# Laying a head's own-block attention scores over those of the block before by a predicated copy

### Which function is being tuned?

```python
def swa_banded(q, k, v, sinks):
    ...
    kb, vb = with_prev(k), with_prev(v)          # the block before, then the own block: 256 keys
    q_off = jnp.arange(ATTN_BLOCK)[:, None]
    k_off = jnp.arange(2 * ATTN_BLOCK)[None, :] - ATTN_BLOCK
    rel = q_off - k_off
    band = (rel >= 0) & (rel < WINDOW)
    in_seq = (jnp.arange(nb)[:, None, None] > 0) | (k_off[None] >= 0)
    mask = (band[None] & in_seq)[:, None, None]
    o = sink_attend(qb, kb, vb, mask, sinks)
    ...

def sink_attend(q, k, v, mask, sinks):
    s = jnp.einsum('...qkrd,...skd->...krqs', q, k).astype(jnp.float32) * ATTN_SCALE
    s = jnp.where(mask, s, -jnp.inf)
    sink = sinks.astype(jnp.float32).reshape(KV_HEADS, REP, 1, 1)
    m = jnp.maximum(jnp.max(s, axis=-1, keepdims=True), sink)
    p = jnp.exp(s - m)
    p = p / (jnp.sum(p, axis=-1, keepdims=True) + jnp.exp(sink - m))
    return jnp.einsum('...krqs,...skd->...qkrd', p.astype(v.dtype), v)
```

### What does the change do?

The scores of the block before are copied from PSUM to a buffer of 128 columns per head by ScalarE (`act_before`, new), and VectorE lays the own block's scores over them with a predicated copy where k <= q. The scale moves into the exponential and the maximum's comparison with the sinks. The exponential, the maximum and the normalisation then work on 128 columns per head, and TensorE turns one 128x128 block per head. At eviction VectorE splits the turned block into two with 0/1 triangles (four multiplications from PSUM); the evictions of turned scores on ScalarE are gone. In the first tile the buffer is filled with a large negative number in place of the copy.

```diff
-    c[:, C_BAND:C_BAND + P] = np.where(q > r, 0.0, -BIG)
-    c[:, C_BAND + P:C_BAND + 2 * P] = np.where(q <= r, 0.0, -BIG)
+    c[:, C_LOW:C_LOW + P] = q <= r
+    c[:, C_HIGH:C_HIGH + P] = r > q
...
-        s = sb("s", [P, NH, 2 * P])
+        flat_s = sb("s", [P, NH * 2 * P])[:, :]
+        s = flat_s[:, 0:NH * P].rearrange("p (h k) -> p h k", h=NH)
...
+        PAIRS_OUT = ((0, 3), (2, 5), (1, 4), (3, 6))
...
+        def act_before(act, tile):
+
+            for i, (h2, b) in enumerate(PAIRS_OUT):
+                act.wait_ge(scored, 4 * tile + (i + 5))
+                act.activation(s[:, 2 * h2:2 * h2 + 2, :], bank[b][:, :].rearrange("p (a w k) -> p a w k", a=2, w=2)[:, :, 0, :], ACT.Copy).then_inc(before, 1)
...
-                    act.activation(s[:, hh, :], s[:, hh, :], ACT.Exp, bias=top[:, 1, hh:hh + 1], accum_out=top[:, 2, hh:hh + 1])
+                    act.activation(s[:, hh, :], s[:, hh, :], ACT.Exp, scale=SCALE, bias=top[:, 1, hh:hh + 1], accum_out=top[:, 2, hh:hh + 1])
...
-                now(act, "ptm", tile)
-                last(act, "pv", tile)
-                act.activation(pT[:, 0, 0].rearrange("p a b -> p (a b)"), bank[4][:, :], ACT.Copy)
-                act.activation(pT[:, 0, 1].rearrange("p a b -> p (a b)"), bank[2][:, :], ACT.Copy).then_inc(S["pta"], 1)
...
                 act_z(act, tile + 1, n_next)
                 if n_next == P:
+                    act_before(act, tile + 1)
                     act_conv(act, tile + 1)
...
-                for i, (h2, b) in enumerate(((0, 3), (2, 5), (1, 4), (3, 6))):
-                    dve.wait_ge(scored, 4 * tile + (i + 5))
-                    ins = dve.scalar_tensor_tensor(
-                        out=s[:, 2 * h2:2 * h2 + 2, :], in0=bank[b][:, :].rearrange("p (a b) -> p a b", a=2), scalar=SCALE,
-                        in1=mask[:, :, :].rearrange("p a b -> p (a b)").unsqueeze(1).to_broadcast([P, 2, 2 * P]),
-                        op0=ALU.mult, op1=ALU.add)
+                if first:
+                    dve.memset(s[:, :, :], -BIG)
+                    dve.drain()
+                for i, (h2, b) in enumerate(PAIRS_OUT):
+                    if first:
+                        dve.wait_ge(scored, 4 * tile + (i + 5))
+                    else:
+                        dve.wait_ge(before, 4 * tile + (i - 3))
+                        dve.sem_inc(E_["free"], 1)
+                    ins = dve.copy_predicated(s[:, 2 * h2:2 * h2 + 2, :], con[:, C_LOW:C_LOW + P].bitcast(U32).unsqueeze(1).to_broadcast([P, 2, P]),
+                                              bank[b][:, :].rearrange("p (a w k) -> p a w k", a=2, w=2)[:, :, 1, :])
...
-                dve.tensor_tensor(top[:, 0, :], top[:, 0, :], sink[:, :], ALU.max)
+                dve.scalar_tensor_tensor(out=top[:, 0, :], in0=top[:, 0, :], scalar=SCALE, in1=sink[:, :], op0=ALU.mult, op1=ALU.max)
...
-                dve.tensor_copy(pT[:, 1, 0].rearrange("p a b -> p (a b)"), bank[3][:, :])
-                dve.tensor_copy(pT[:, 1, 1].rearrange("p a b -> p (a b)"), bank[7][:, :]).then_inc(S["ptb"], 1)
+                for kv in range(NKV):
+                    for blk, half in enumerate((con[:, C_HIGH:C_HIGH + P], tri)):
+                        ins = dve.tensor_tensor(pT[:, kv, blk], bank[(4, 7)[kv]][:, :].rearrange("p (r q) -> p r q", r=REP),
+                                                half.unsqueeze(1).to_broadcast([P, REP, P]), ALU.mult)
+                ins.then_inc(S["ptb"], 1)
...
-                now(pe, "prob xtk cbm", tile)
+                now(pe, "prob", tile)
                 for kv in range(NKV):
-                    for blk in range(2):
-                        for r in range(REP):
-                            ins = pe.transpose(bank[(4, 2, 3, 7)[kv * 2 + blk]][:, r * P:(r + 1) * P], s[:, kv * REP + r, blk * P:(blk + 1) * P], ident)
+                    for r in range(REP):
+                        ins = pe.transpose(bank[(4, 7)[kv]][:, r * P:(r + 1) * P], s[:, kv * REP + r, :], ident)
...
-                now(pe, "pta ptb vc", tile)
+                now(pe, "ptb vc", tile)
```

More of the change, by code:

```diff
@@ L63 @@
 CREDIT = 2
-C_ID, C_TRI, C_STRICT, C_ONES, C_BAND, C_IOTA, C_CHOICE = 0, 128, 256, 384, 512, 768, 896
+C_ID, C_TRI, C_STRICT, C_ONES, C_LOW, C_HIGH, C_IOTA, C_CHOICE = 0, 128, 256, 384, 512, 640, 768, 896
 C_SLOT = C_CHOICE + 2 * (TILES + 1)
@@ L163, in layer_kernel @@
         eps = sb("eps", [P, 16])
-        mask = sb("mask", [P, 2, P])
         x = [sb(f"x{u}", [P, D]) for u in range(2)]
@@ L226, in layer_kernel @@
         q_blk = sb("q_blk", [P, DEC, NKV, REP])
-        flat_s = s[:, :, :].rearrange("p a b -> p (a b)")
         ps = flat_s[0:NH, 0:DEC * P].rearrange("p (b s) -> p b s", b=DEC)
@@ L307, in layer_kernel @@
         for name in ("ssq xs xm xT tapa tapc projq projk projz proja projc qe qkv vc rawa dtp dl dta z rawc cumm cum ecd qsq qs qkr qkt qkc "
-                     "se smax pexp prob ptm pta ptb pv at convd xcs xtm xtk xdt xde xd rmin rexpd cbm md ydm yf "
+                     "se smax pexp prob ptm ptb pv at convd xcs xtm xtk xdt xde xd rmin rexpd cbm md ydm yf "
                      "stm std ysq ys yg ytm gt conva woa wob hra hres hsq hs td ttm tt lgm sel gex rsel rankm rankd").split():
@@ L327, in layer_kernel @@
         scored = sem("scored")
+        before = sem("before")
         cum_moved = sem("cum_moved")
@@ L709, in _ @@
         def _(act):
-            credit(act, "ssq tapa tapc qe qkv vc dl z rawa rawc ecd pexp pta at xcs xtk rexpd ysq hsq tt gex")
+            credit(act, "ssq tapa tapc qe qkv vc dl z rawa rawc ecd pexp at xcs xtk rexpd ysq hsq tt gex")
             act.sem_inc(mix_out, 16)
@@ L1049, in _ @@
             dve.memset(q_blk[:, :, :, :], 0.0)
-            dve.memset(mask[:, 0, :], -BIG)
             dve.memset(lg[:, :], -BIG)
@@ L1096, in _ @@
             dve.wait_ge(con_in, 16)
-            dve.tensor_copy(mask[:, 1, :], con[:, C_BAND + P:C_BAND + 2 * P])
             dve.tensor_copy(rank[:, TILES], con[:, C_RANK:C_RANK + 2])
@@ L1102, in dve_tile @@
             def dve_tile(tile, u, n_next, x_need, spilled, first=False):
-                for i, (h2, b) in enumerate(((0, 3), (2, 5), (1, 4), (3, 6))):
-                    dve.wait_ge(scored, 4 * tile + (i + 5))
-                    ins = dve.scalar_tensor_tensor(
-                        out=s[:, 2 * h2:2 * h2 + 2, :], in0=bank[b][:, :].rearrange("p (a b) -> p a b", a=2), scalar=SCALE,
-                        in1=mask[:, :, :].rearrange("p a b -> p (a b)").unsqueeze(1).to_broadcast([P, 2, 2 * P]),
-                        op0=ALU.mult, op1=ALU.add)
+                if first:
[9 more added lines that the diff above has]
+                                              bank[b][:, :].rearrange("p (a w k) -> p a w k", a=2, w=2)[:, :, 1, :])
                 ins.then_inc(S["se"], 1)
                 dve.drain()
-                if first:
-                    dve.tensor_copy(mask[:, 0, :], con[:, C_BAND:C_BAND + P])
                 dve.tensor_reduce(top[:, 0, :], s[:, :, :], AX.X, ALU.max)
                 dve.drain()
-                dve.tensor_tensor(top[:, 0, :], top[:, 0, :], sink[:, :], ALU.max)
+                dve.scalar_tensor_tensor(out=top[:, 0, :], in0=top[:, 0, :], scalar=SCALE, in1=sink[:, :], op0=ALU.mult, op1=ALU.max)
                 dve.drain()
```

### Where does the old version spend its time?

The page is one execution under the profiler, slowest core; times in us unless marked ns, Lnnn a source line. Parts: engine busy times, 40 slices in busy tenths (PEclk is TensorE's granted clock), DMA queues, the critical chain, the costliest instruction groups (busy, mean ns, idle before and its releaser), DMA issues.

```text
span 799.6 us, 13073 instructions
## 1 busy us (share of the span) xinstructions
PE 739.9 (93%) x4340; PEld 539.2 (67%) x4340; DVE 495.4 (62%) x1217; ACT 273.1 (34%) x653; POOL 248.7 (31%) x301
## 2 busy tenths in 40 slices
PE   5999999999999999999999999976997979897795
PEld 2958586877768585866565553546886767676683
DVE  1679889797978798896745774653443434343343
ACT  1453553635454544535432321211221212121121
POOL 0243342423433433422000331003543434343422
PEclk9999999999999999999999999986999999899898
DMA  9900303030111822031597886113998979798832
GB/s 309 357 28 1 108 1 108 1 108 0 69 38 37 227 87 56 0 109 61 189 307 252 298 257 248 55 56 105 294 309 280 287 255 283 248 290 255 248 80 38
DMA packets 58876, 126.72 MB, mean 158 GB/s; under 512 B 15940, under 2 KB 28260, under 8 KB 58684
## 3 DMA queue, kind: packets, MB, share of 16 engines
q1 hardware_dynamic: 47284, 99.92, 37.1%
q0 software_dynamic: 9216, 17.85, 9.6%
q10 hardware_dynamic: 2336, 8.46, 2.7%
HBM read 109.86 MB, written 33.16 MB: 179 GB/s over the span
## 4 chain that ended last, share of the span: by engine, by line
PE 39%; DMA 16%; issue 15%; DVE 15%; POOL 5%; DVEq 4%; POOLq 3%; ACT 2%; SPq 1%; ACTq 0%
DMA w_arena<-in_w_down 15%; PE bank L1778 10%; PE bank L2104 9%; DVE cv L1074 6%; PE bank L2110 4%; PE bank L1760 3%; PE bank L1720 3%; PE bank L1711 3%; POOL rstd L1530 2%; POOLq L1573 2%; POOLq L1529 1%; DVEq L931 1%; DVEq L1072 1%; PE bank L1802 1%; POOL cv L1574 1%
## 5 line engine op out<-in xcount | busy, mean ns | idle before, releaser
L2104 PEld LDWEIGHTS bank<-w_arena 128*128 128x128 f32 x992 | 127.2, 210 | 45.3 <-issue 37.0
L2104 PE MATMUL bank<-w_arena 128*128 128x128 f32 x992 | 129.8, 294 | 26.0 <-DMA w_arena<-in_w_down 25.0
L1778 PE MATMUL bank<-w_out_sb,mix_back 128*128 128x512 f32 x256 | 116.8, 600 | 0.0
L1468 DVE TENSOR_TENSOR w_arena<-w_arena,bank 128x128 f32<-128x128 f32 x32 | 9.2, 288 | 136.9 <-ACT w_arena L866 136.9
L1778 PEld LDWEIGHTS bank<-w_out_sb,mix_back 128*128 128x128 f32 x256 | 46.3, 190 | 50.3 <-issue 50.1
L1720 PE MATMUL bank<-w_arena,tT 128*128 128x512 f32 (+1 forms) x192 | 73.4, 537 | 1.4 <-DMA w_arena<-in_w_in 1.4
L1720 PE MATMUL bank<-w_arena,xT 128*128 128x512 f32 (+1 forms) x192 | 71.6, 526 | 0.0
L1074 DVE SCALAR_TENSOR_TENSOR cv<-raw,par,cv 128x128 f32<-128x128 f32 x192 | 68.9, 420 | 2.4
L2110 PE MATMUL bank<-w_arena 128*128 128x512 f32 x124 | 60.4, 610 | 0.7 <-DVE w_arena L1468 0.7
L1528 POOL TENSOR_TENSOR stat<-stat,eps 128x1 f32<-128x1 f32 (+4 forms) x35 | 9.6, 275 | 162.4 <-ACT junk L671 89.4
L1760 PEld LDWEIGHTS bank<-xT,w_arena 128*128 128x128 f32 x512 | 58.4, 192 | 0.5
(11 more groups left out here) (316 smaller groups left out, 1221.8 us busy)
## 6 DMA issues: line engine op xcount, KB each, us to landing
w_arena<-in_w_gate SPq DMA_DIRECT2D x31, 512.0 KB, 5.3
w_arena<-in_w_up SPq DMA_DIRECT2D x31, 512.0 KB, 9.3
w_arena<-in_w_down SPq DMA_DIRECT2D x31, 512.0 KB, 22.4
x<-in_x_prompt SPq DMA_DIRECT2D x16, 512.0 KB, 5.5
w_arena<-in_w_in SPq DMA_DIRECT2D x3, 2048.0 KB, 14.1
mix_back<-in_x_prompt_by_channel SPq DMA_DIRECT2D x8, 512.0 KB, 3.9
cum_rows<-cum_dram SPq DMA_DIRECT2D x8, 512.0 KB, 4.5
mix_dram<-mix SPq DMA_DIRECT2D x8, 512.0 KB, 5.3
```

What stands on the lines that cost most here:

```text
L1778: ins = pe.matmul(bank[out_bank(i, c)][:, :], mix_back[tile % 2][:, k, :], w_out[:, k, 512 * c:512 * c + 512], start=k == 0, stop=k == KC - 1)
L2104: ins = pe.matmul(out[:, a * P:(a + 1) * P], gu[:, a, k, :], xgT[w % 2][:, k, :], start=k == 0, stop=k == KC - 1)
```

### How long did it take before?

| | |
|---|---|
| time, median of 3 runs | 801.75 us (800.38 to 803.02) |
| span of the profiled execution | 799.6 us |
| TensorE matmul busy | 739.9 us, 93% |
| VectorE busy | 495.4 us, 62% |
| ScalarE busy | 273.1 us, 34% |
| GpSimd busy | 248.7 us, 31% |

### Faster or slower?

New time over old: 0.993, so faster.

| | before | changed |
|---|---|---|
| time, median | 801.75 us (5 runs, 800.05 to 803.02) | 795.88 us (5 runs, 793.87 to 799.98) |
| span of the profiled execution | 799.6 us | 798.1 us |
| ratio to before | | 0.993, 95% interval 0.9906 to 0.9955 |

The kernel became 0.7% faster, 5.9 us by the medians. Measured a second time beside the kernel before, it took 794.35 us against 802.65 us, a ratio of 0.9897 (0.987 to 0.9923). Ratios and intervals are taken over all executions and differ by up to 0.2% from the quotient of the two medians beside them. The profiled execution, of 799.98 us, was the slowest of its five; part of what it lost is found under the experiments.

The account below looks back on a forecast made before the run. TensorE's matmul stream was taken to limit the loop over eight tiles, with VectorE close behind. Savings of 7.6 + 1.8 - 0.8 = 8.6 us, nearly all passed on, gave 793.5 us, between 788.5 and 800.

Parts of the forecast that it names:

- Half of the transposes go, 0.95 us per tile, 7.6 us in all: TensorE, loop over eight tiles: 16 probability transpose records in 1.9 us per tile become 8, saving 7.6 us.
- The waits for the decay, 1.8 us, go too: TensorE's wait for the masked decay, 1.8 us over four tiles, disappears because VectorE's savings lie before the decay product.
- 0.1 us of stall per tile for the masked evictions: VectorE's four masked evictions add about 1.3 us before the next keys, fitting 1.6 us of slack; 0.8 us stall allowed.
- ScalarE's four added copies stand in time that it spends waiting: In the tile loop, ScalarE's four new copies fall in its waiting time.
- The sum: Loop gain: 7.6 us transposes plus 1.8 us decay wait minus 0.8 us stall, 8.6 us, nearly all passed on.
- 3.5 us saved on VectorE before the decay, so the wait goes: VectorE's score eviction, maximum and normalisation on half the columns save an estimated 3.5 us before the decay product.
- The rival that was named: Masked halves take twice the copy's time, keys about 4 us later, TensorE stalls 2.4 us per tile; near 811 us (slower: 0.08).

### Why was the prediction right?

The cause of the gain is that TensorE has eight 128x128 transposes less per tile in a loop that its stream of matmuls limits, together with VectorE delivering the scan's masked decay (the product that TensorE multiplies right after the transposes) early enough for that. Eight transposes are worth 0.87 us of a tile's period, the time from one tile's scores to the next's. With the transposes put back alone the kernel took 800.83 us (0.9999 of before), with the transposes taken away alone 802.56 us (0.9989); with both parts it took 795.88 us (0.993) and, measured again, 794.35 us (0.9897). Neither part is worth anything that the time shows without the other. In the traces the seven periods between the eight tiles took 308.23 us before, 306.25 with the transposes put back, 310.36 with the transposes alone taken away, and 300.64 with both parts: the transposes were worth 5.6 us with the rest of the change in place, and cost 2.1 us without it.

- *Half of the transposes go, 0.95 us per tile, 7.6 us in all.* Right in kind, a little large. The period without stalls falls from 43.75 to 42.88 us, 0.87 us per tile, 7.0 us over eight. The 1.9 us that was halved for the forecast holds the end of the group's last matmul, which lies under the next group: in a tile without a stall that group starts 1.75 us after the sixteen transposes and 0.87 us after the eight.
- *The waits for the decay, 1.8 us, go too.* They did: the seven periods before hold 2.0 us above seven times 43.75, those after 0.5 us above seven times 42.88, so 1.5 us were won.
- *0.1 us of stall per tile for the masked evictions.* The masked evictions took what was forecast, 683 ns each against 692 for the copy, and the slack of the next tile's keys went from 1.6 to 0.2 us, close to the forecast of 0.3. TensorE's weight loads wait 0.3 us per tile for the evictions, but the shortest periods are just the transposes shorter, so the 0.8 us taken off for this was not lost.
- *ScalarE's four added copies stand in time that it spends waiting.* They did: in the third tile they were done 0.9 us before VectorE came to lay the own block's scores over them.
- *The sum.* Seven periods and the eighth tile's transposes give 7.6 + 0.9 = 8.5 us, against 8.6 us forecast. That the sums agree so well is luck in part: 0.6 us too much for the transposes and 0.3 for the waits were made up for by the 0.8 us taken off and not lost. The second measurement of the time (8.3 us by the medians) agrees, the first (5.9 us) is lower. The first trace, of the slowest execution, began its first tile's scores 0.9 us later than the trace of the kernel before, and 1.6 us of wait and a slow group of matmuls (6.5 in place of 3.6 us) at the third tile's output projection gave some 4.6 us more back; the second trace shows neither. This tells of that one execution; why the first median was lower is open. The stages behind the loop pass most of the gain on, but with differences from one execution to the next that are larger than a microsecond.
- *3.5 us saved on VectorE before the decay, so the wait goes.* The size was too generous. In the third tile the evictions, the maximum and the normalisation together lost 1.0 + 1.1 + 0.5 = 2.6 us, but two instructions on eight columns that now fall under GpSimd's long operations (one of them in a new form, with the scale) grew from 0.17 and 0.16 to 0.82 and 1.04 us and took 1.5 us of it back. With 0.9 us from the shorter exponentials on ScalarE, the way from the first eviction to the decay became 2.0 us shorter (16.35 to 14.39 us). And VectorE came to the scores 1.0 us later (3.60 in place of 2.62 us after their start). So the decay was ready 17.99 us after the start of the scores in place of 18.97, 0.98 us earlier, and TensorE with eight transposes less wants it 0.87 us earlier. The prediction read the wait as one that would plainly go. In this tile it shrank by a tenth of a microsecond, and TensorE still waits a little; from the second tile to the seventh the decay came 0.5 to 1.7 us earlier after the start of the scores.

That last point is the one that could have failed. With VectorE as slow as before and the transposes gone, TensorE waited 0.9 to 1.4 us for the decay in four of seven tiles, and behind three of these waits the granted clock fell (0.66 over the next 5 us); a period with such a wait took up to 46.18 us in place of 42.88. The rival that was named, masked evictions at twice the copy's time, is refuted by their 683 ns.

### What carries over to other kernels?

Work taken from an engine without gaps is won only up to the next arrival: before counting it, look up by how much each result that this engine consumes comes early, and shorten the producer by what is lacking. Here the decay was late in four tiles of seven and less than 0.7 us early in the others, while the keys were 1.0 to 1.7 us early, and the change had to move the first and could spend the second. Count a shorter chain by when its last result is ready, not by the columns taken away: half the columns took 18% from the normalisation, and two tiny operations ate 1.5 us.

### What did the runs show of the hardware?

- A stall of TensorE could cost more than its wait. With the transposes alone taken away, TensorE waited 0.96, 0.87, 1.40 and 1.00 us in four tiles. The periods with these waits were 2.9, 1.1, 3.3 and 2.9 us longer than one without. After the three that cost most the granted clock was 0.66 over about 5 us, between 1.2 and 2.4 GHz; after the one of 0.87 us it stayed at 1.00, and so it did in the kernel before after a wait of 0.69 us, where the period was 1.0 us longer than its shortest.
- VectorE instructions on eight columns took 0.32 to 1.85 us when they met an operation of GpSimd; one of those below (L928) takes 0.17 us in the other tiles. In the changed kernel:

```profile
136.69 2.46 POOL L1580 TENSOR_TENSOR cv<-cum_rows,cum 128x1024 f32<-128x1024 f32 x1 [4.84 <-ACT xc L709]
138.35 0.82 DVE L1123 SCALAR_TENSOR_TENSOR top<-top,par 128x8 f32<-128x8 f32 x1
...
139.31 2.77 POOL L1583 TENSOR_SCALAR cv<-cv 128x1024 f32<-128x1024 f32 x1 [0.16 <-issue]
139.32 1.04 DVE L1126 TENSOR_TENSOR top<-par,top 128x8 f32<-128x8 f32 x1
...
159.75 1.90 POOL L1556 TENSOR_TENSOR mix_back<-mix_back,par 128x1024 f32<-128x1024 f32 x1
159.82 1.85 DVE L928 TENSOR_TENSOR dt<-dt,par 128x8 f32<-128x8 f32 x1 [0.41 <-issue]
```

In the third pair VectorE's instruction ends within 0.02 us of GpSimd's (161.67 and 161.65), and in the first as well (139.17 and 139.15). The instruction of the first pair does so in each of the tiles from the second to the eighth, where it takes 0.32 to 1.50 us. The Trainium skill's page "SBUF — State Buffer", section "Who interferes with whom", says that the two engines contend only for a shared pair of ports, which is an exclusive lock. If the lock is held to the end of GpSimd's operation, the shorter instruction ends with it, as here. The second pair does not fit that: VectorE's instruction ended at 140.36 us, while GpSimd's operation, begun 0.01 us earlier, ran until 142.08, and in two other tiles it took only 0.16 us beside the same operation.
- The predicated copy of 256 columns from PSUM with a broadcast mask took 438 ns, two thirds of the 684 ns that the copy of 512 columns with scale and mask had taken.
